# Sampled attention with two query banks, and expert rows fetched within each stage

**Profiler page.** One profiled execution on the slowest core, in us unless ns is written; L12 is line 12 of the kernel. 1 busy time (PEld: TensorE's weight loads), 2 busy tenths in 40 slices (PEclk: granted clock), 3 DMA queues, 4 the chain that ended last, 5 costly groups with the idle time before them and its releaser, 6 DMA issues. The chain is left out here.

```text
span 3792.9 us, 30326 instructions
## 1 busy us (share of the span) xinstructions
PE 2866.7 (76%) x9486; PEld 1610.6 (42%) x9486; DVE 2472.7 (65%) x5235; ACT 927.4 (24%) x2188; POOL 1008.3 (27%) x746
## 2 busy tenths in 40 slices
PE   6749469535972795446398518699999999999998
PEld 5437334333531442322153316445555555555554
DVE  2231746784869667876477689666666666666666
ACT  1220111642311114611133025411112111121111
POOL 0000024222420343154143000033333333333332
PEclk9769689667986897766699758899999999999999
DMA  6233289557970896565698315599999999999996
GB/s 218 75 111 139 81 347 390 205 203 256 403 312 17 341 376 257 203 218 175 237 384 354 111 48 212 216 413 397 396 394 401 409 409 398 394 396 399 397 405 250
DMA packets 249838, 1075.90 MB, mean 284 GB/s; under 512 B 25336, under 2 KB 87800, under 8 KB 162240
## 3 DMA queue, kind: packets, MB, share of 16 engines
q0 software_dynamic: 99872, 704.82, 47.4%
q1 hardware_dynamic: 149808, 369.17, 25.8%
HBM read 1008.35 MB, written 65.55 MB: 283 GB/s over the span
## 5 line engine op out<-in xcount | busy, mean ns | idle before, releaser
L1588 POOL DMA_INDIRECT arena<-in_experts,arena x640 | 913.3, 1427 | 1951.6 <-DVE arena L1631 1929.6
L1631 DVE SCALAR_TENSOR_TENSOR arena<-arena 128x1024 f32<-128x1024 f32 x640 | 821.0, 1283 | 105.0 <-ACT arena L1609 104.8
L1667 DVE CUSTOM_DVE_ANT_0 arena<-arena 128x1024 f32<-128x1024 f32 x640 | 782.0, 1222 | 81.8 <-DMA arena<-in_experts,arena 76.3
L2238 PE MATMUL d_s_ps<-arena 128*128 128x384 f32 x2048 | 687.6, 487 | 21.0 <-DMA arena<-in_ut 20.9
L2247 PE MATMUL d_acc<-arena 128*128 128x512 f32 x1536 | 679.4, 592 | 0.0
L2238 PEld LDWEIGHTS d_s_ps<-arena 128*128 128x128 f32 x2048 | 386.9, 189 | 327.4 <-issue 80.2
L2247 PEld LDWEIGHTS d_acc<-arena 128*128 128x128 f32 x1536 | 290.9, 189 | 341.6 <-issue 307.4
L1607 ACT ACTIVATE arena<-arena 128x1 f32<-128x1 f32 x640 | 129.2, 202 | 952.6 <-DVE arena L1667 951.9
L2293 DVE TENSOR_TENSOR arena<-arena 128x384 f32<-128x384 f32 x128 | 71.7, 560 | 442.6 <-ACT arena L2270 431.5
L1609 ACT ACTIVATE arena<-arena 128x1 f32<-128x1 f32 x640 | 188.4, 294 | 20.8
L2270 ACT ACTIVATE arena<-d_s_ps 128x384 f32<-128x384 f32 x128 | 63.0, 492 | 440.9 <-PE d_s_ps L2238 440.9
(11 more groups left out here) (446 smaller groups left out, 3308.4 us busy)
## 6 DMA issues: line engine op xcount, KB each, us to landing
arena<-in_ut SPq DMA_DIRECT2D x128, 512.0 KB, 12.7
arena<-in_vd SPq DMA_DIRECT2D x128, 512.0 KB, 9.5
arena<-in_w_t SPq DMA_DIRECT2D x96, 512.0 KB, 8.3
wd_scratch<-arena SPq DMA_DIRECT2D x12, 2048.0 KB, 6.5
arena<-wd_scratch SPq DMA_DIRECT2D x16, 1536.0 KB, 25.7
arena<-in_w_n SPq DMA_DIRECT2D x9, 2048.0 KB, 7.6
arena<-in_w_out SPq DMA_DIRECT2D x24, 512.0 KB, 8.3
arena<-in_w_query SPq DMA_DIRECT2D x24, 512.0 KB, 3.5
```

Of the source, the lines that this page charges most:

```text
L1588: pool.indirect_dma_start(out=c["ring"][:, s0 % RING, :], out_offset=None, in_=self.io["experts"], in_offset=bass.IndirectOffsetOnAxis(ap= ...
L1631: dve.scalar_tensor_tensor(out=h, in0=c["ring"][:, r, D:2 * D], scalar=c["coef"][:, r:r + 1], in1=h, op0=ALU.mult, op1=ALU.add).then_inc(s ...
L1667: dve.tensor_tensor_reduce(out=u, in0=u, in1=self.entry(i)["n2"], scale=1.0, scalar=0.0, op0=ALU.mult, op1=ALU.add, accum_out=c["dots"][:, ...
L2238: last = nc.tensor.matmul(s_ps[j % 2][:, 0:DN], us[j % NU][:, k, :], n2t[:, :, k, :], start=(k == 0), stop=(k == KD - 1))
```

**Starting point.**

| | before |
|---|---|
| median of 3 runs | 3791.6 us (3787.95 to 3791.97) |
| profiled execution, its own time | 3794.72 us |
| its span in the profile | 3792.9 us |
| mean granted TensorE clock | 0.86 |
| TensorE busy | 2866.7 us (76%) |
| VectorE busy | 2472.7 us (65%) |
| ScalarE busy | 927.4 us (24%) |
| GpSimd busy | 1008.3 us (27%) |
| bytes moved | 1075.90 MB, mean 284 GB/s |
| expert gathers (L1588) | 640, 913.3 us of GpSimd |

**Reference program.**

```python
# attention of the 8 sampled tokens, each over 512 cached keys and its own key
k_all = jnp.concatenate([k_past, ka_s], axis=1)
v_all = jnp.concatenate([v_past, va_s], axis=1)
s = jnp.einsum('bqhcd,bkhcd->bhcqk', q, k) * (DH_QK ** -0.5)
p = jax.nn.softmax(s, axis=-1)
a = p[:, :, 0] - lam * p[:, :, 1]
o = jnp.einsum('bhqk,bkhd->bqhd', a, v)
# recurrence of the 8 sampled tokens
S = jnp.exp(lt)[..., None] * S + kt[..., None] * vt[..., None, :]
o = jnp.einsum('bhk,bhkv->bhv', qt, S)
# PEER: 8 heads x 16 experts per token, idx from a top-k routing
u = expert_u[idx]
a = gelu(einsum('td,thkd->thk', xb, u))
v = expert_v[idx]
out = einsum('thk,thkd->td', w * a, v)
```

**Change tried.** In attend_sample the spread queries alternate between two PSUM banks and VectorE reads them there, with no copy by ScalarE; the spread inputs of the state are read from PSUM as well. The scores of the eight tokens against their own keys are computed for all of them at once before the loop, and are brought into the score bank by one small product. The ring of cached rows has seven buffers and not six. In every stage but dense, GpSimd issues the gathers of the stage's own slots alone. In route, GpSimd waits for the last query before it goes on.

```diff
-        NRING = 6
+        NRING = 7
...
-        qb_ps = banks.ps("qb_ps", [P, 512])
-        kb_ps = banks.ps("kb_ps", [P, 512])
+        qb_ps = [banks.ps(f"qb_ps{u}", [P, 512]) for u in range(2)]
...
+            def spread_q(b):
+                if b >= 2:
+                    pe.wait_ge(q_used, b - 1)
+                nc.tensor.matmul(qb_ps[b % 2][:], c["pick"][:, b, :], c["q_new"][:], start=True, stop=True
+                                 ).then_inc(q_spread, 1)
+
+            spread_q(0)
+            spread_q(1)
             for b in range(NS):
-                if b >= 1:
-
-                    pe.wait_ge(q_used, b)
-                nc.tensor.matmul(qb_ps[:], c["pick"][:, b, :], c["q_new"][:], start=True, stop=True)
-                nc.tensor.matmul(kb_ps[:], c["pick"][:, b, :], c["k_new"][:], start=True, stop=True
-                                 ).then_inc(q_spread, 1)
                 if b == 0:
                     pe.wait_ge(s_landed, 32)
                 else:
-                    pe.wait_ge(v_copied, b)
+                    pe.wait_ge(kv_ready, b)
                 nc.tensor.matmul(v_ps[:].rearrange("p h d -> p (h d)"), c["pick"][:, b, :], i_s,
                                  start=True, stop=True).then_inc(v_spread, 1)
+                if b + 2 < NS:
+                    spread_q(b + 2)
+            pe.wait_ge(own_ready, 1)
+            nc.tensor.matmul(pr_scores[:, PAGES * P:PAGES * P + 1], own_sco.rearrange("p c b h -> p (c b h)"),
+                             ones, start=True, stop=True)
             pe.wait_ge(s_ready, 1)
-            for g in range(G):
+            for g in range(PAGES):
...
-                if b == NRING - 1:
+                if b == NRING - 2:
                     states()
...
         def _(act):
-            for b in range(NS):
-                act.wait_ge(q_spread, b + 1)
-                if b >= 1:
-                    act.wait_ge(q_used, b)
-                nc.scalar.copy(q_b[:], qb_ps[:]).then_inc(q_copied, 1)
-                act.wait_ge(v_spread, b + 1)
-                if b >= 1:
-                    act.wait_ge(kv_ready, b)
-                nc.scalar.copy(v_sb[:], v_ps[:]).then_inc(v_copied, 1)
-                if b == 0:
-                    side.act(*HEAD)
+            side.act(*HEAD)
...
+            link.mark(v.memset(ones, 1.0))
+            link(v.tensor_tensor(own, c["k_new"], c["q_new"], ALU.mult))
+            link(v.tensor_reduce(own_sum, own.rearrange("p (h c d) -> p h c d", h=H, c=2), AX_X, ALU.add))
+            for k in range(2):
+                last = v.tensor_tensor(own_sco[:, k], bcast(own_sum[:, :, k], [NS, NS, H], 1),
+                                       c["pick"][:, :, 0:H], ALU.mult)
+                last.then_inc(own_ready, 1) if k else link(last)
             side.dve(*HEAD)
             for b in range(NS):
...
-                dve.wait_ge(q_copied, b + 1)
+                dve.wait_ge(q_spread, b + 1)
                 dve.wait_ge(row_landed[r], 16 * PAGES * (b // NRING + 1))
-                link(v.tensor_tensor(k_rows, k_rows, bcast(q_b[:], [P, PAGES, 512], 1), ALU.mult))
+                v.tensor_tensor(k_rows, k_rows, bcast(qb_ps[b % 2][:], [P, PAGES, 512], 1), ALU.mult
+                                ).then_inc(q_used, 1)
+                dve.wait_ge(q_used, b + 1)
...
-                link(v.tensor_tensor(own[:], kb_ps[:], q_b[:], ALU.mult))
-                last = v.tensor_reduce(sco[:, PAGES, :, b, :].rearrange("p c h -> p h c"),
-                                       own[:].rearrange("p (h c d) -> p h c d", h=H, c=2), AX_X, ALU.add)
-                last.then_inc(q_used, 1)
-                dve.wait_ge(q_used, b + 1)
...
-                dve.wait_ge(v_copied, b + 1)
+                dve.wait_ge(v_spread, b + 1)
                 if b:
                     dve.wait_ge(new_ready, b)
-                v.tensor_tensor(kv[:], v_sb[:], bcast(k_s[:, :, b], [P, H, DV], 2), ALU.mult).then_inc(kv_ready, 1)
+                v.tensor_tensor(kv[:], v_ps[:], bcast(k_s[:, :, b], [P, H, DV], 2), ALU.mult).then_inc(kv_ready, 1)
...
     def stage(self, build, g):
         share, self.open, self.last, self.head, self.tail = SHARES[g.name, build]
+        self.ahead = 0 if build is not dense else RING - self.LAG
...
-        to = min(self.open * SLOTS, self.due(done, total) + RING - self.LAG)
+        to = min(self.open * SLOTS, self.due(done, total) + self.ahead)
...
         def _(pool):
+            pool.wait_ge(q_done, HP)
             side.pool(*TAIL)
```

More of the change, by code:

```diff
@@ L962, in attend_sample @@
         kv = m.sb("kv", [P, H, DV])
-        v_sb = m.sb("v_sb", [P, H, DV])
         i_s = m.sb("i_s", [NS, H * DV])
@@ L967, in attend_sample @@
         oat = m.sb("oat_s", [P, H, NS])
-        q_b = m.sb("q_b", [P, 512])
-        own = m.sb("own", [P, 512])
-        sco = m.sb("sco", [P, G, 2, NS, H])
+        own = m.sb("own", [NS, 512])
+        own_sum = m.sb("own_sum", [NS, H, 2])
+        own_sco = m.sb("own_sco", [NS, 2, NS, H])
+        ones = m.sb("as_ones", [NS, 1])
+        sco = m.sb("sco", [P, PAGES, 2, NS, H])
         pr = m.sb("pr", [NR, G * PAGE])
@@ L985, in attend_sample @@
         o_ps = banks.ps("as_o_ps", [NS * H, H, DV])
-        f_ps = kb_ps
+        f_ps, ot_ps = qb_ps[1], qb_ps[0]
         v_ps = banks.ps("hs_v_ps", [P, H, DV])
@@ L992, in attend_sample @@
         q_spread = top.sem("as_q_spread")
-        q_copied = top.sem("as_q_copied")
+        own_ready = top.sem("as_own_ready")
         q_used = top.sem("as_q_used")
@@ L1013, in attend_sample @@
         v_spread = top.sem("hs_v_spread")
-        v_copied = top.sem("hs_v_copied")
         kv_ready = top.sem("hs_kv_ready")
@@ L1110, in _ @@
             for h in range(H):
-                last = nc.tensor.transpose(qb_ps[:, h * NS:(h + 1) * NS], o_sb[:, h, :], ident[0:NS, 0:NS])
+                last = nc.tensor.transpose(ot_ps[:, h * NS:(h + 1) * NS], o_sb[:, h, :], ident[0:NS, 0:NS])
             last.then_inc(on_turned, 1)
@@ L1133, in _ @@
             act.wait_ge(on_turned, 1)
-            nc.scalar.activation(oat, qb_ps[:, 0:H * NS].rearrange("p (h b) -> p h b", h=H),
+            nc.scalar.activation(oat, ot_ps[:, 0:H * NS].rearrange("p (h b) -> p h b", h=H),
                                  ACT.Copy, scale=c["subln"][:, 0:1]).then_inc(oat_stored, 1)
@@ L1531, in __init__ @@
         self.at = {"dve": 0, "act": 0, "pool": 0}
-        self.begun = self.given = self.share = self.open = self.head = self.tail = 0
+        self.begun = self.given = self.share = self.open = self.head = self.tail = self.ahead = 0
         self.asked = self.stored = 0
```

**Effect.** Run time went up by 0.74%.

The changed kernel took 3818.61 us (median of 4 runs, 3814.72 to 3822.6) against 3791.51 us before: a ratio of 1.0074 with a 95% interval of 1.0056 to 1.0091, so it is slower by 27 us. The span of the profiled execution grew from 3792.9 to 3820.9 us, the mean granted TensorE clock is 0.859 against 0.86, and the bytes moved are the same, 1075.90 MB.

A forecast was written before the change was run, and what follows sets the result against it. VectorE was taken to set the pace in the sampled attention, and row fetches to delay stage ends or starts elsewhere. Terms: -30 + 8 - 30 + 48 - 15 = -19 us, so 3773 us, range 3742 to 3804 us.

The forecast's parts named there:

- The loop of the sampled attention: attend_sample: no wait for ScalarE's query copy, no own product and sum, 30 us gained; 8 us given back behind the softmax.
- The emptier ends of stages and starts of the routing: Stage ends and routing starts: six 1 MB rows no longer in flight there, 30 us gained.
- The collision: Stage starts: rows fetched against the stage's own loads; 8 us each in two merges, one projection, dense, two output stages, 48 us lost.
- 15 us for the rest: Everything outside the named terms: a gain of 15 us in the sum, given without further detail.
- The way to the other side: Collision costs 8 us at all ten starts with loads, small gains at the ends: about 3815 us; slower had chance 0.16.

**Why the prediction was wrong.**

The main cause of the measured outcome: expert rows that used to be fetched at the end of a stage are now fetched at the start of the next one, 6 MB at a time and together with that stage's own first loads. With only this order of fetches changed, the kernel before took 3848.2 us, 56.5 us more; with only the new attention, it took 3764.2 us, 27.6 us less. The whole is the sum of a real gain and a loss twice as large. In a merge the first matrix product moved from 16.2 to 31.1 us after the stage's start, while the DMA engines ran at a share of 0.99 and 381 GB/s; 6.3 MB at that rate are 16.5 us, near the delay of 14.9 us. Letting GpSimd wait in the merges until the stage's weights had landed brought the first product back to 15.7 us and the two stages to 1.9 and 8.2 us below the kernel before.

How the loads were held up can be read from the DMA queues of the changed kernel, from 1870 to 1885 us in the third group's merge (packets, MB, share of 16 engines; q0 carries the gathers, q1 the loads):

```profile
q0 software_dynamic: 699, 5.14, 82.8%
q1 hardware_dynamic: 721, 1.10, 19.5%
```

The two queues moved nearly the same number of packets, but a gather's packet has 7.4 KB there and a load's 1.5 KB, so that the loads got 18% of the bytes: 1.10 MB in 15 us. In the same stage before the change, from 1860 to 1870 us, they had the engines for themselves and moved 3.93 MB in 10 us:

```profile
q1 hardware_dynamic: 2041, 3.93, 105.1%
```

In dense the counts are equal too: from 2460 to 2476 us after the change 829 packets of gathers with 5.48 MB and 830 of loads with 1.01 MB. The Trainium skill ("DMA: Bandwidth & Descriptors", section "Issuing engines are not separate DMA queues") says that transfers started by different engines run on the same 16 DMA engines and interleave. The traces agree: gathers of GpSimd delayed loads of SyncE by 9 to 15 us. Another section of that page of the Trainium skill, "Queues, rings and completion order", says that a DMA engine takes turns between its queues, a packet at a time. The equal counts agree with it.

Where a stage's start has neither loads nor an early use of rows the burst cost nearly nothing: the prompt's attention in the second and third group got six gathers at its start as well and lost 0.8 and 0.3 us.

Point by point:

- The loop of the sampled attention was to give 30 us and to lose 8 us behind the softmax, -22 us. The sequences went from 10.6 to 6.71 us each, and the loop became 28.8 us shorter; the expert rows behind the softmax took 7.8 us more. Both terms were right. The stage measured -26.2 us, because its first keys came 3.2 us earlier and its end was 2 us shorter as well.
- The emptier ends of stages and starts of the routing were to give 30 us. The second group's project (-6.6 us), the two routings (-8.0 us), a gap of 15.8 us between the third group's merge and its routing that shrank to 10.5 us, and ScalarE's waits for the store at the end of the two output stages (from 5.24 to 2.18 us and from 9.79 to 2.19 us) give 30.6 us. This was right. Of the 9.91 us of one gather's issue that the prediction had counted, some 5 us were on the path, since VectorE had rows to work on in the meantime.
- The collision was to cost 8 us in each of two merges, one projection and dense, and as much in two output stages, 48 us. In the output stages VectorE now waited 9.04 and 7.80 us for its first row, as forecast; with the gain at the store taken out, these stages lost 13.4 us. But the merges lost 12.9 and 13.2 us (the latter counted to its own last instruction, without the shorter gap behind it), project 9.8 and dense 15.0 us: 50.9 us where 32 us was forecast. The mechanism was right and the price too low by 19 us. The two merges and dense, whose first work needs several MB of loads, lost nearly the whole transfer of the burst, since the loads got 18% and 16% of the bytes in the stretches above.
- "15 us for the rest", which the sum takes as a gain, is the step that failed. No row stood behind it. The rest contained the two recurrence stages (hgrn) that have expert rows; their first work is a load as well, and they were left out of the list of collisions. They lost 8.0 and 9.5 us, and with small differences elsewhere (3.0 us, no more than scatter) the rest cost 20.5 us. ScalarE stood 8.80 and 10.62 us there for a load for which it had not waited before. That the load behind the burst is the cause, and not VectorE's wait for its first row, shows in the third group when three rows are fetched ahead: VectorE used its first row without a wait, and ScalarE still stood 10.06 us for the load.

By these terms -26.2 - 30.6 + 64.3 + 20.5 = +28 us of the span, where -19 us was forecast; 35.5 of the 47 us between them are in the last point and 16.3 us in the collision, with 4.8 us the other way in the first two. The way to the other side that the prediction named, a collision of 8 us at all ten starts that have loads and small gains at the ends, gives about 3815 us, near what was measured; that is in part luck, since the gains at the ends were the full 30 us and the losses nearly twice 8 us in some stages.

What stays open: in the third group's project and in dense, holding the gathers until the first loads had landed gave back only 2.9 and 0.6 us, since late rows took the place of late loads. A fetch ahead is the only order seen in which these two stages lose little (-1.5 and +3.2 us with only the attention changed), and how far each of the two waits would go alone was not separated. Nor was it separated how much of a load's delay is its share of the DMA engines and how much is SyncE standing in the issue of the load ahead of it.

**What to carry to other kernels.**

A prefetch across a stage's end can put its bytes into time in which the stage at hand needs few loads; taken away, they land at the next start, where the stage's own loads are what everybody waits for. When a change moves transfers, list every stage whose first work is a load, find out in each how busy the DMA engines are in its first 20 to 30 us, and see how large the packets on both sides are. Here gathers with packets five times as large left the loads 18% of the bytes, and a stage that needed several MB first lost nearly the whole transfer of the burst (6 MB at 380 GB/s, some 16 us), while one that needed 0.8 MB lost 8 to 10 us. If the transfers can't go earlier, letting their issuer wait until the stage's first loads have landed can hide them: it did in the two merges, and did not in project and dense, where the rows were then late. The fastest kernel measured keeps the fetches ahead and changes the attention alone (3764.2 us).

**What the runs showed of the hardware.**

A gather queue and a load queue that both had work moved equal numbers of packets (699 and 721 in 15 us of a merge, 829 and 830 in 16 us of dense), although a gather's packet was about five times as large as a load's.

Issues of SyncE that take 0.43 to 0.66 us most of the time took up to 7.67 us in a merge and 13.44 us in dense while six gathers were in flight, so that the loads behind them were not even issued. The same two issues, the first of w_t and of in_vd, took 2.71 and 3.38 us before the change, when the engines were full of the stage's own loads.

VectorE's product of 128x2048 with a broadcast operand took 2.28 us with that operand in PSUM and 2.29 us with it in SBUF: the copy to SBUF bought that product nothing.
